# Splitting the recurrence's weight tiles on ScalarE and VectorE instead of GpSimd, in an eight-core RG-LRU + PEER decoder layer

### What is the reference?

```python
h = layer_norm(concat([meta, x]))
proj = h @ w_in                      # xr (1024), gate_r (1024), xp (512), g_logits (2048)
# RG-LRU branch
xc = causal_depthwise_conv4(xr) + conv_b
r = sigmoid(xc @ w_rg + b_rg); i = sigmoid(xc @ w_ig + b_ig)      # 4 blocks of 256x256
log_a = 8 * r * log_sigmoid(lru_L); a = exp(log_a)
h_t = a_t * h_(t-1) + sqrt(1 - a_t^2) * i_t * xc_t                # a scan over the sequence
y_a = (h * gelu(gate_r)) @ w_proj_a
y_b = pooling_branch(xp) @ w_proj_b
merged = sigmoid(g_a) * y_a + sigmoid(g_b) * y_b
h = layer_norm(2**0.25 * h + merged @ w_out)
# PEER: product keys, 8 heads x top 16 of 128x128 experts per token
ids, wts = retrieve(h @ w_q, sub_keys)
ffn = sum_e wts_e * gelu(u_e . h) * v_e                           # gathered rows of u and v
return layer_norm(2**0.25 * h + ffn)[:, 16:]
```

### Which lines change?

The twelve high halves go to ScalarE (`weight_high(m)`, a Copy activation) and the twelve low halves to VectorE (`weight_low(m)`, a subtraction), each at a fixed place in the engine's order. The products of chunks 6 and 7 go back to VectorE. GpSimd's queue holds DMAs alone. On VectorE `transposed(2)` moves ahead of `rows_low(1)`, and on ScalarE weight_high(0) stands between the two halves of `rows_high(1)`.

```diff
@@ -75,8 +75,6 @@
 
 GLA_FILL = (2, 3, 5, C, C)
 GLB_FILL = (0, 0, 0, 4, C)
-
-POOL_PRODUCTS = (6, 7)
 
 RETRIEVE_AT = {6 + TOPK * rd: rd + 1 for rd in range(ROUNDS - 1)}
 
@@ -275,7 +273,6 @@
             sem(s) for s in ("ri_done", "ri_evac", "gi_done", "a2_done", "mm_done", "mult_done", "ya_ready"))
         pooled_ready, xp_ready, poolt_done, poolt_ready, mixt_done, mixt_ready = (
             sem(s) for s in ("pooled_ready", "xp_ready", "poolt_done", "poolt_ready", "mixt_done", "mixt_ready"))
-        b_ready = sem("b_ready")
         mrg_ready, mgt_done, mgt_act, mgt_dve = (sem(s) for s in ("mrg_ready", "mgt_done", "mgt_act", "mgt_dve"))
         pst_ready, pst_done, nvar_ready, nsd_ready, h1_ready = (
             sem(s) for s in ("pst_ready", "pst_done", "nvar_ready", "nsd_ready", "h1_ready"))
@@ -361,16 +358,6 @@
         def _(pool):
             G = nc.gpsimd
 
-            for m in range(len(RNN)):
-                raw = ring[:, ring_slot(("rnn", m)), :]
-                pool.wait_ge(*ring_full(("rnn", m)))
-                if m >= 2:
-                    pool.wait_ge(*rnn_multiplied(m - 2))
-                G.tensor_scalar(whi[:, m % 2, :], raw, 1.0, 0.0, ALU.mult, ALU.add).then_inc(rnn_hi, 1)
-                pool.wait_ge(rnn_hi, m + 1)
-                G.tensor_tensor(wlo[:, m % 2, :], raw, whi[:, m % 2, :].bitcast(F32), ALU.subtract)\
-                    .then_inc(rnn_split, 1)
-
             pool.wait_ge(x_done, len(X_UNITS))
             for k in range(C):
                 G.dma_start(wo[:, k, :], wo_d[k * P:(k + 1) * P, :]).then_inc(wo_in, 16)
@@ -380,10 +367,6 @@
                 G.dma_start(lnh[half * OWN:(half + 1) * OWN, :, :, :].rearrange("p n k d -> p (n k d)"),
                             ln_d[half:half + 1, :].partition_broadcast(OWN)).then_inc(lnh_in, 16)
 
-            for c in POOL_PRODUCTS:
-                pool.wait_ge(mult_done, c + 1)
-                pool.wait_ge(gi_done, c + 1)
-                G.tensor_tensor(X[:, c, :], X[:, c, :], M[:, c % 4, :], ALU.mult).then_inc(b_ready, 1)
             G.dma_start(keys[:, :, :], keys_d).then_inc(keys_in, 16)
 
             pool.wait_ge(h1_ready, 2)
@@ -678,9 +661,15 @@
                                         ACT.Identity, bias=par[:, BIN + c:BIN + c + 1], scale=par[:, GIN + c:GIN + c + 1])
                 ins.then_inc(rows_act, 1)
 
-            def rows_high(t):
+            def weight_high(m):
+                act.wait_ge(*ring_full(("rnn", m)))
+                if m >= 2:
+                    act.wait_ge(*rnn_multiplied(m - 2))
+                S_.activation(whi[:, m % 2, :], ring[:, ring_slot(("rnn", m)), :], ACT.Copy).then_inc(rnn_hi, 1)
+
+            def rows_high(t, parts=range(2)):
                 row, rows = TILES[t]
-                for b in range(2):
+                for b in parts:
                     act.wait_ge((rows_act, rows_dve)[b], t + 1)
                     chunks = slice(b * C // 2, (b + 1) * C // 2)
                     S_.activation(ht_hi[:, chunks, row:row + rows], transposed_rows(t)[:, chunks, :], ACT.Copy)\
@@ -703,10 +692,13 @@
             transposed(OWN_TILE)
             transposed(1)
             deviation(2)
-            rows_high(1)
+            rows_high(1, (0,))
+            weight_high(0)
+            rows_high(1, (1,))
             transposed(2)
             rows_high(2)
             rows_high(OWN_TILE)
+            weight_high(1)
             deviation(3)
             x_out(0, 0)
             transposed(3)
@@ -781,7 +773,9 @@
                                   scale=par[:, PSC + g:PSC + g + 1]).then_inc(mixt_ready, 1)
 
             x_out(0, 1)
+            weight_high(2)
             x_out(1, 1)
+            weight_high(3)
 
             for b, bank in enumerate(GELT_BANK):
                 act.wait_ge(gelt_done, b + 1)
@@ -791,10 +785,13 @@
             xc_high(0)
             xc_high(1)
             x_out(2, 1)
+            weight_high(4)
             x_out(3, 0)
             x_out(3, 1)
+            weight_high(5)
             act.wait_ge(lam_ready, 1)
             gates_out(0)
+            weight_high(6)
             for c in (2, 3):
                 xc_high(c)
             decay(0)
@@ -807,7 +804,9 @@
             for c in (4, 5):
                 x_out(c, 0)
                 x_out(c, 1)
+                weight_high(c + 3)
             gates_out(1)
+            weight_high(9)
             for c in (4, 5):
                 xc_high(c)
             for c in (2, 3):
@@ -817,11 +816,13 @@
                 multiplier(c)
             x_out(6, 0)
             x_out(6, 1)
+            weight_high(10)
 
             ch.done(S_.activation(lam[:, 11, 1:2], lam[:, 11, 0:1], ACT.Tanh))
             x_out(7, 0)
             xc_high(6)
             x_out(7, 1)
+            weight_high(11)
             gates_out(2, range(3))
             xc_high(7)
             gates_out(2, (3,))
@@ -897,6 +898,11 @@
                 V.tensor_scalar(row, row, mv[0:rows, t, 0:1], rstd[0:rows, t:t + 1], ALU.subtract, ALU.mult)\
                     .then_inc(h_ready, 1)
 
+            def weight_low(m):
+                dve.wait_ge(rnn_hi, m + 1)
+                V.tensor_tensor(wlo[:, m % 2, :], ring[:, ring_slot(("rnn", m)), :], whi[:, m % 2, :].bitcast(F32),
+                                ALU.subtract).then_inc(rnn_split, 1)
+
             def rows_low(t):
                 row, rows = TILES[t]
                 for b in range(2):
@@ -924,10 +930,12 @@
             row_stats(2)
             row_norm(2)
             transposed(1)
+            transposed(2)
             rows_low(1)
-            transposed(2)
+            weight_low(0)
             rows_low(2)
             rows_low(OWN_TILE)
+            weight_low(1)
             row_stats(3)
             row_norm(3)
             row_stats(4)
@@ -1021,11 +1029,8 @@
             def recurrence(c):
                 dve.wait_ge(mult_done, c + 1)
                 dve.wait_ge(gi_done, c + 1)
-                if c in POOL_PRODUCTS:
-                    dve.wait_ge(b_ready, POOL_PRODUCTS.index(c) + 1)
-                else:
-                    ch.done(V.tensor_tensor(X[:, c, :], X[:, c, :], M[:, c % 4, :], ALU.mult))
-                    ch.wait()
+                ch.done(V.tensor_tensor(X[:, c, :], X[:, c, :], M[:, c % 4, :], ALU.mult))
+                ch.wait()
                 ch.done(V.tensor_tensor_scan(M[:, c % 4, :], A[:, c % 4, :], X[:, c, :], 0.0, ALU.mult, ALU.add))
                 ch.wait()
                 dve.wait_ge(gelt_ready, 2)
@@ -1036,16 +1041,21 @@
                     .then_inc(ya_ready, 1)
 
             dve.wait_ge(par_in, 16)
+            weight_low(2)
             conv(0)
+            weight_low(3)
             conv(1)
             xc_low(0)
             xc_low(1)
             lru_constants()
             for n in range(2):
                 conv(2 * n + 2)
+                weight_low(3 * n + 4)
                 conv(2 * n + 3)
+                weight_low(3 * n + 5)
                 for c in (2 * n, 2 * n + 1):
                     gated_input(c)
+                weight_low(3 * n + 6)
                 xc_low(2 * n + 2)
                 xc_low(2 * n + 3)
                 for c in (2 * n, 2 * n + 1):
@@ -1053,8 +1063,10 @@
             recurrence(0)
             recurrence(1)
             conv(6)
+            weight_low(10)
             recurrence(2)
             conv(7)
+            weight_low(11)
             xc_low(6)
             xc_low(7)
             recurrence(3)
```

### Where does the old version spend its time?

The page is one execution under the profiler, slowest core; times in us unless marked ns, Lnnn a source line. Parts: engine busy times, 40 slices in busy tenths (PEclk is TensorE's granted clock), DMA queues, the critical chain, the costliest instruction groups (busy, mean ns, idle before and its releaser), DMA issues.

```text
span 393.3 us, 4057 instructions; the slowest of 8 cores (386.8 to 393.3 us)
## 1 busy us (share of the span) xinstructions
PE 270.2 (69%) x1387; PEld 141.9 (36%) x1387; DVE 259.4 (66%) x588; ACT 104.4 (27%) x234; POOL 132.6 (34%) x110
## 2 busy tenths in 40 slices
PE   3779969799998878988624566435665265666860
PEld 3456869598795633553101100001100010110420
DVE  3987999859899383344689544796447974444461
ACT  1527223527755861011312000121001200000020
POOL 0520743336174130126131733316443063444000
PEclk9969998999999898999875855558555585555895
DMA  7999994671876999949999999999999999999930
GB/s 202 314 332 317 332 316 170 177 257 47 254 282 214 301 287 323 358 127 285 312 342 341 342 338 337 337 344 339 329 346 332 332 350 324 348 337 342 342 131 27
DMA packets 22423, 112.75 MB, mean 287 GB/s; under 512 B 2930, under 2 KB 3186, under 8 KB 14082
## 3 DMA queue, kind: packets, MB, share of 16 engines
q0 software_dynamic: 11008, 73.93, 56.0%
q1 hardware_dynamic: 11106, 38.45, 30.1%
q10 hardware_dynamic: 288, 0.11, 0.2%
HBM read 111.70 MB, written 0.26 MB: 285 GB/s over the span
## 4 chain that ended last, share of the span: by engine, by line
DMA 33%; DVE 28%; PE 24%; issue 7%; ACT 4%; POOL 1%; SPq 0%; DVEq 0%; POOLq 0%
DMA uv<-uv_d,idx 32%; PE ps L426 11%; DVE X L996 6%; PE ps L419 3%; PE ps L421 3%; PE ps L420 3%; DVE M L1029 2%; DMA htok<-xs_d 2%; DVE X L992 2%; DVE ht_lo L905 1%; DVE X L1027 1%; POOL uv L403 1%; DVE xrp L989 1%; PE ps L628 1%; DVE diag L1222 1%
## 5 line engine op out<-in xcount | busy, mean ns | idle before, releaser
L426 PE MATMUL ps<-uv,diag 128*64 128x512 f32 x256 | 102.9, 920 | 83.6 <-DVE diag L1222 83.3
L1215 DVE CUSTOM_DVE_ANT_0 junk<-h1dup,uv 128x1024 f32<-128x1024 f32 x64 | 78.4, 1226 | 67.9 <-DMA uv<-uv_d,idx 67.6
L403 POOL DMA_INDIRECT uv<-uv_d,idx x63 | 72.7, 1155 | 119.1 <-PE ps L426 106.3
L426 PEld LDWEIGHTS ps<-uv,diag 128*64 128x64 f32 x256 | 18.5, 182 | 164.0 <-DVE diag L1222 159.6
L871 ACT ACTIVATE gz<-z 128x1 f32<-128x1 f32 x64 | 13.0, 203 | 150.5 <-DVE z L1215 150.5
L419 PE MATMUL ps<-ht_hi,whi 128*128 128x256 f32 (+1 forms) x128 | 39.0, 305 | 6.0 <-ACT xrp L694 3.4
L369 POOL TENSOR_SCALAR whi<-ring 128x1024 fp32r<-128x1024 f32 x12 | 14.8, 1236 | 70.8 <-PE ps L421 56.9
L421 PE MATMUL ps<-ht_hi,wlo 128*128 128x256 f32 (+1 forms) x128 | 38.1, 298 | 0.0
L420 PE MATMUL ps<-ht_lo,whi 128*128 128x256 f32 (+1 forms) x128 | 38.0, 297 | 0.0
L371 POOL TENSOR_TENSOR wlo<-ring,whi 128x1024 fp32r<-128x1024 f32 x12 | 31.3, 2605 | 1.0
L419 PEld LDWEIGHTS ps<-ht_hi,whi 128*128 128x128 f32 x128 | 25.9, 203 | 9.8 <-issue 5.4
(11 more groups left out here) (178 smaller groups left out, 380.2 us busy)
## 6 DMA issues: line engine op xcount, KB each, us to landing
ring<-wgl_d SPq DMA_DIRECT2D x16, 512.0 KB, 15.0
ring<-wq_d SPq DMA_DIRECT2D x16, 512.0 KB, 20.5
ring<-wrnn_d SPq DMA_DIRECT2D x12, 512.0 KB, 14.0
ring<-wgr_d SPq DMA_DIRECT2D x8, 512.0 KB, 14.5
ring<-wpa_d SPq DMA_DIRECT2D x8, 512.0 KB, 11.2
wo<-wo_d POOLq DMA_DIRECT2D x8, 512.0 KB, 14.2
ring<-wxp_d SPq DMA_DIRECT2D x4, 512.0 KB, 13.5
ring<-wpb_d SPq DMA_DIRECT2D x4, 512.0 KB, 6.2
```

The costliest lines, as they stand in the source:

```text
L403: G.indirect_dma_start(uv[:, j % BUFS, :], None, uv_d, bass.IndirectOffsetOnAxis(ap=idx[:, j:j + 1], axis=0))\
L426: last = mm(ps[half * OWN:(half + 1) * OWN, bank, :], stationary, tile[:, half * HD:(half + 1) * HD], start=start, stop=stop)
L1215: V.tensor_tensor_reduce(junk[:, :], h1dup[:, :], uv[:, j % BUFS, 0:D], 1.0, 0.0, ALU.mult, ALU.add, z[:, j:j + 1]).then_inc(z_ready, 1)
```

### How long did it take before?

| | before |
|---|---|
| time, median of 3 runs | 396.59 us (396.26 to 396.91) |
| span of the profiled execution, slowest core (core 6) | 393.3 us |
| spans of the 8 cores | 386.8 to 393.3 us |
| outside of the span (median time less span) | 3.3 us |
| busy: PE / DVE / ACT / POOL | 270.2 / 259.4 / 104.4 / 132.6 us |
| moved by DMA | 112.75 MB, mean 287 GB/s |

### What happened to the run time?

The kernel now needs 2.5% less time.

| | before | after |
|---|---|---|
| time, median | 396.74 us (396.26 to 396.91, 4 runs) | 386.5 us (385.45 to 393.88, 4 runs) |
| ratio of comparable runs | | 0.9748, 95% interval 0.9724 to 0.9772 |
| spans of the 8 cores | 386.8 to 393.3 us | 375.3 to 383.6 us |
| busy PE / DVE / ACT / POOL, slowest core | 270.2 / 259.4 / 104.4 / 132.6 us | 266.6 / 241.7 / 115.4 / 83.4 us |

What follows compares the result with a forecast made beforehand. Up to 175 us the bound changes between VectorE's chain and TensorE, then gathers bind. Terms -1.6, -2.3, -0.9, +0.1, -3.3, -1.4 and -0.6 sum to -10.0 us: 396.6 to 386.6 us, range 383.5 to 391.5.

Steps and rivals of the forecast that it cites:

- The blocking: VectorE stands still during GpSimd's subtractions: line 992 takes 2.71 us instead of 0.56, four convolutions 25.3 instead of 12.4.
- The prices: Cost per split: low half on VectorE 1.23 us, high half on ScalarE 1.08 us, bounds 0.97 to 1.25.
- The front: Up to 43 us: TensorE starts x_unit(0,0) 1.6 us earlier, at 21.5; VectorE is through with the pooling sums at 41.5.
- 43 to 77 us: VectorE decides: gates_of(0) starts 3.9 us earlier, at 59.3, after 3.0 us idle; transposes start 4.8 earlier, at 72.3.
- The decays' wait: TensorE's wait of 2.56 us at 77.12 behind ScalarE's decays, forecast to be gone.
- 77 to 124 us: TensorE decides: the shift stays at -4.7 us if splits are ready; weight_low(10) is done at 109.0, just when wanted.
- Rival B: An in-order wait eats part, as gates_of(2) waits for weight_low(10): 389 to 394 us, say 391; chance 0.13.
- 124 to 152 us: TensorE's waits and one clock dip go: recurrence(4) starts 9.4 us earlier, at 130.8; yat(7) comes 10.0 earlier, at 139.5.
- The clock in the ya stage: TensorE waits before the last three ya tiles, so a lower clock may cost 0 to 3.5 us up to wo; 0 taken.
- Rival C: DMA takes the gain back before the expert loop; if transfers were 20% slower nothing is gained, 396 us; chance 0.06.
- Rival D: The blocking isn't GpSimd's; VectorE stays as slow with 16 us more to do: 404 us; chance 0.06.
- Rival E: No clock dip at gates_of(0) and ya at full clock: 381 to 384 us, say 382.5; chance 0.05.

Runs made afterwards that it cites:

- idle_reads: The changed kernel plus two copies and two subtractions of 128x512 per split on GpSimd, on scratch nobody waits for: 400.61 us, ratio 1.0125 to the kernel before.
- idle_writes: The changed kernel plus eight GpSimd memsets of 128x512 per split, writes alone, at the old splits' places: 387.12 us, ratio 0.9794 to the kernel before.
- ya_warm: The changed kernel with 8 identity transposes on TensorE ahead of each wait for yat[5], [6] and [7]: 383.23 us, ratio 0.9688 to the kernel before.
- wo_later: The changed kernel, but GpSimd issues the wo tiles only when gates_of(2) is done: two comparable runs, 387.52 and 388.67 us, no ratio.
- low4_early: The changed kernel with weight_low(4) moved ahead of conv(2) on VectorE: 378.94 us, ratio 0.9585 to the kernel before.

### Why was the prediction right, point by point?

- **The blocking.** Shown. Line 992 went from 1448 ns in the mean to 555 and the 24 steps of line 996 to 18.5 us (19 forecast). idle_reads brings the loss back with work that nobody waits for, and idle_writes, as long but without reads, doesn't.
- **The prices.** weight_low 1.22 us (1.23 taken from line 1215), weight_high 1.05 us (1.08; bounds 0.97 to 1.25).
- **The front.** x_unit(0,0) at 21.62 (21.5), VectorE through with the sums at 40.84 (41.5).
- **43 to 77 us.** gates_of(0) at 58.50 (59.3) after a wait of 2.79 (3.0), with 1.6 us of clock behind it (1.4 charged). That is core 3; by core it was 0, 1.6 or 2.8 us, so the term is a draw between cores and not a fixed cost. The transposes at 71.43 (72.3). The decays' wait is gone as forecast.
- **77 to 124 us.** weight_low(10) ended at 107.97 and gates_of(2) started at 108.09 without a wait (109.0 and 109.1). Rival B's place was as near as it was called; it didn't decide.
- **124 to 152 us.** recurrence(4) at 129.28 (130.8), yat(7) at 138.05 (139.5): 11.5 us sooner than before, not 10.0. The 1.5 us are small surpluses of the steps above: 0.9 by the transposes and 0.6 after them.
- **The clock in the ya stage, the term that failed.** "0 to 3.5 us, I take 0." From the last ya tile to wo the changed kernel lost it: yat(7) came 11.5 us sooner, wo (144.95, 154.5 before) only 9.6. That is 1.9 us, and ya_warm takes it out. This error and the 1.5 us of surplus cancel, and that the forecast meets the median to 0.1 us is partly luck: with one of them alone it would have been off by 1.5 to 2 us. It is luck too that the sum, made on core 6, met core 3: core 6 itself gained 15.0 us up to the first gather, core 3 8.0.
- **Rival C.** It didn't come: the first gather was wanted at 164 and issued at 164.84, released by VectorE. But its room was overstated. The transfers were to be done by 158 to 161; the DMA engines were busy for 0.87 or more of the time up to 162 and fell to 0.05 only behind 164. And wo had less than the 6.5 us of wo_later to spare. As wo was issued at 118.28 before, behind GpSimd's last split, the removal of the splits was needed for the gain here too; that is argued from wo_later. The price was read off the total of the transfers and not off the tiles that are waited for.
- **Rival D** needed VectorE to stand still for another reason. idle_reads is nearly that case made by hand: 1.25% slower than before, where D's 404 us would be 1.9%.
- **Rival E** (no dip at gates_of(0), ya at full clock, 382.5 us) is what cores 1, 2 and 6 did: spans of 375.3 to 378.7, with the 3.3 us around them 378.6 to 382.0. It didn't decide, because the slowest of the other cores did. low4_early, which also takes the wait away, brings all eight cores there.

### What carries over to other kernels?

When GpSimd computes beside VectorE, compare one VectorE instruction with and without it at the same shape before counting what the move adds: here 16 us of work taken over freed 34 (259.4 - 241.7 + 16). After such a move look for the new wait that is queued behind the moved work, and count the clock behind it: one subtraction moved ahead of one convolution was worth 8.4 us (7 by the ratios), where the whole change had given 8.2 (9 by the ratios) on the same chip. Look at all cores, not only at the slowest: here they run one program, and their spans differ by 8 us, in step with the clock's dips. Work left on GpSimd did little harm where it only wrote to SBUF, where VectorE read PSUM (four evictions of line 913 took 1.35 us beside GpSimd's work and 1.36 without it), or where VectorE had nothing that TensorE waited for.

### What did the runs show of the hardware?

- A GpSimd instruction that reads SBUF held VectorE's two-source SBUF instructions until it ended: 8- and 21-element ones too (2.36 us for 0.17, 1.01 for 0.18). It held a one-source tensor_scalar as well (2.71 and 2.51 us for 0.56). Memsets of GpSimd don't hold the two-source ones (769 ns in the mean of 24, with and without them), but they hold a one-source tensor_scalar (689 ns for 555).
- A wait of TensorE of 2.8 us was followed by a stretch at the lower level on five of eight cores in one execution of the changed kernel and on all eight in another; it cost 1.6 or 2.8 us, and nothing on the other three. 20 transposes put into the wait removed it on all eight cores. Three gaps of 0.8, 1.1 and 1.1 us between ya's tiles were followed by another such stretch on four and on seven of eight cores, and on none when the wait 75 us earlier was gone; it cost 2.3 to 2.6 us in most cases.
- Eight tiles of 512 KB issued 7.3 us later landed up to 27.6 us after issue instead of 22.7 (one core against another), beside the tiles of another queue that had gone out meanwhile (that these are the cause was argued, not tried).
